# Hybrid diffusion backbone on eight cores: the first pass's tokens, ring weights and output projection move into the mixers' last steps, and the second mask moves ahead of the first division

### Which function is being tuned?

```python
for l in range(DEPTH):                       # DEPTH = 2, D_MODEL = 1024
    h_ctx = modulate(rmsnorm(xc, norm1_g[l]), csh1, csc1)
    y_ctx, ctx_states = token_mixers(h_ctx @ w_in[l], *layer_params, zero_states(Bsz))
    h_lat = modulate(rmsnorm(x, norm1_g[l]), sh1, sc1)
    y_lat, _ = token_mixers(h_lat @ w_in[l], *layer_params, ctx_states)
    x = x + g1 * (y_lat @ w_out[l])
    x = x + g2 * sq_relu_mlp(modulate(rmsnorm(x, norm2_g[l]), sh2, sc2), mlp_w1[l], mlp_w2[l])
    if l < DEPTH - 1:
        xc = xc + cg1 * (y_ctx @ w_out[l])
        xc = xc + cg2 * sq_relu_mlp(modulate(rmsnorm(xc, norm2_g[l]), csh2, csc2), mlp_w1[l], mlp_w2[l])
return rmsnorm(x, final_g)

def token_mixers(...):                       # three head groups, both directions
    # A) RG-LRU: conv, gates, scan   (2 blocks of 128 channels)
    # B) GLA, chunked                (3 pairs of heads)
    # C) mLSTM, chunked              (3 pairs of heads); per chunk:
    num = einsum(w, v) + einsum(e_in, q, C_prev)
    den = maximum(abs(sum(w) + e_in * (q . n_prev)), exp(-m_row))
    h = num / den
    ...
    y = head_rmsnorm(y_raw, head_norm_g) * gate
    return y, states
```

### What does the change do?

- XT of pass 0 is loaded at step 33 of the mixers, once the output of chunk 24 is done and the last state scan; the first ring weights wait for the same instead of `ended`. XT of pass 1 is still loaded at `ended`. For that XT0, the ring and H2 are laid out in SBUF over tiles that are dead by then, and H2 becomes eight tiles.
- Pass 0's output projection (8 blocks k of 128 output channels, two token ranges each) is issued in the loop: in layer 0 blocks 0-2, 3-5 and 6-7 at the ends of steps 36, 37 and 38; in layer 1 blocks 0-3 and 4-7 at the ends of steps 37 and 38. It uses banks 0, 1, 2 and 7 now, as the mixers' other work does. VectorE's residual adds stand at the ends of the same steps.
- In every step with four tiles the scores of the second half stand ahead of the first half's values on TensorE, and the second mask ahead of the first division and of the gating of the chunk before on VectorE.

No matmul, byte or elementwise operation is added or removed. The diff without blank lines and without the moved bodies of `out_proj` and `taken` and the renaming `H2[:, k, ...]` to `H2[k][:, ...]`:

```diff
@@ -232,18 +232,25 @@
         return PRM[:, l, o + i:o + i + 1]
+    h2_off = R
     at[0] = R
-    H2_, h2_off = tile('H2', 8 * 768, BF16); H2 = v3(H2_, 768)
-    A1X, _ = tile('A1X', 8 * 768, BF16)
+    H2 = [tile('H2%d' % k, 768, BF16)[0] for k in range(6)]
+
+    at[0] = R + 10624
+    XT0_, _ = tile('XT0', 8 * 768)
     RING = [tile('RING%d' % i, 4096, BF16)[0] for i in range(NR)]
-    XT1_, _ = tile('XT1', 8 * 768)
+    EARLY = at[0]
+    H2 += [tile('H2%d' % k, 768, BF16)[0] for k in range(6, 8)]
     TM = [tile('TM%d' % i, 512)[0] for i in range(2)]
     TN = [tile('TN%d' % i, 512)[0] for i in range(2)]
+    A1X, _ = tile('A1X', 8 * 768, BF16)
+    XT1_, _ = tile('XT1', 8 * 768)
+    XT = [v3(XT0_, 768), v3(XT1_, 768)]
+    MIXEND = R + 109568
+    assert at[0] <= MIXEND
+    at[0] = MIXEND
+    WO_, wo_off = tile('WO', 8 * D, BF16); WO = v3(WO_, D)
     RS, _ = tile('RS', 768)
-    XT0_, _ = tile('XT0', 8 * 768)
-    XT = [v3(XT0_, 768), v3(XT1_, 768)]
-    MIXEND = at[0]
-    WO_, wo_off = tile('WO', 8 * D, BF16); WO = v3(WO_, D)
     A1Y = [tile('A1Y%d' % i, 24 * 768, BF16, BUF[i][1])[0] for i in range(2)]
     LASTB = v3(tile('LASTB', 4 * T, F32, BUF[(DEPTH - 1 + 1) % 2][1])[0], T // 2)
...
@@ -292,9 +299,11 @@
             else:
                 VW.append(tile('VW%d' % i, NCH * 260, BF16, qoff)[0].rearrange('p (t d h f) -> p t d h f', d=2, h=2, f=65))
         GV.append(v3(tile('GV%d' % i, T, BF16)[0], 128))
-    GU = [tile('GU%d' % d, 65 * NCH)[0] for d in range(2)]
-    GDF = [tile('GDF%d' % d, 65 * NCH)[0] for d in range(2)]
-    GPL = [tile('GPL%d' % d, 512)[0] for d in range(2)]
+        if i == 0:
+            GU = [tile('GU%d' % d, 65 * NCH)[0] for d in range(2)]
+            GDF = [tile('GDF%d' % d, 65 * NCH)[0] for d in range(2)]
+            GPL = [tile('GPL%d' % d, 512)[0] for d in range(2)]
+            assert at[0] >= EARLY
     gen_off = at[0]
     GEN = [[tile('GEN%d%d' % (i, d), 512, BF16)[0] for d in range(2)] for i in range(2)]
     GEP = [[tile('GEP%d%d' % (i, d), 512, BF16)[0] for d in range(2)] for i in range(2)]
...
@@ -371,6 +380,21 @@
         return g_at.at('y', l, NF - 1)
+    def early(e, l):
+
+        e.wait_ge(*out_done(l, NF - 6))
+        e.wait_ge(*v_at.at('s', l, NG - 1, 1))
+
+    def first_ready(l):
+
+        return NF - 5 + (1 if l == 0 else 2)
+
+    def early_blocks(l, n):
+
+        k = n - first_ready(l) - LAG - 2
+        m = 3 if l == 0 else 4
+        return range(k * m, min(8, (k + 1) * m)) if k >= 0 else []
+
     def out_done(l, n):
         return pe_at.at('o', l, n, len(tiles_of(n % 5)) - 1)
...
@@ -403,7 +427,7 @@
         unit = 0
         for l in range(DEPTH):
-            e.wait_ge(*ended(l))
+            early(e, l)
             e.wait_ge(*d_bg[l].at(NU - 1))
             for p in range(len(PASSES[l])):
                 ns = len(PASSES[l][p][2])
...
@@ -725,6 +749,16 @@
                 e.wait_ge(*a_at.at('sq', l, n))
                 chain(ps(b, w), [(BLK64, GSQ[:, 0:w])]).then_inc(*pe_at.up('hn', l, n))
+            passes = PASSES[l]
+
+            def out_proj(p, ks):
+                subs = passes[p][2]
+                for k in ks:
+                    for s, (t0, n, _) in enumerate(subs):
+                        b = RING_AT[(k * len(subs) + s) % 4]
+                        take(b, v_mlp, 'xo', l, p, k, s)
+                        chain(ps(b * 512, n), [(WO[:, g, k * 128:(k + 1) * 128], Y[:, g, t0:t0 + n]) for g in range(8)]).then_inc(*pe_mlp.up('op', l, p, k, s))
+
             for n in range(NF + LAG + 1):
                 on = n - LAG
                 nt = len(tiles_of(on % 5)) if 0 <= on < NF else 0
...
@@ -739,12 +773,12 @@
                     turned_out(on - 1)
                 if 0 <= n - 1 < NF:
                     projected('k', n - 1, (v_at, 'kd', l, n - 1) if is_gla(n - 1) else (a_at, 'kc', l, n - 1))
+                if nt > 2:
+                    scored(on, 1)
                 if nt:
                     po(on, 0)
                 if 0 <= on - 1 < NF:
                     normed(on - 1)
-                if nt > 2:
-                    scored(on, 1)
                 if 0 <= n - 2 < NF:
                     turned_keys(n - 2)
                 if 0 <= n - 1 < NF:
...
@@ -758,23 +792,19 @@
                         projected('g', m, (a_at, 'g', l, m))
                 if 0 <= n - 1 < NF:
                     values(n - 1)
-
-
...
+                ks = early_blocks(l, n)
+                if ks:
+                    if ks[0] == 0:
+                        e.wait_ge(*d_wo.at(l, 1))
+                        e.wait_ge(*g_at.at('y', l, first_ready(l)))
+                    out_proj(0, ks)
             def sums2(p):
                 for s, (t0, n, _) in enumerate(passes[p][2]):
                     o = t0 - passes[p][0]
                     e.wait_ge(*a_mlp.at('sq2', l, p, s))
                     take(s, a_mlp, 'ln2', l, p, s)
-                    chain(ps(s * 512, n), [(ONESb, H2[:, k, o:o + n]) for k in range(8)]).then_inc(*pe_mlp.up('s2', l, p, s))
+                    chain(ps(s * 512, n), [(ONESb, H2[k][:, o:o + n]) for k in range(8)]).then_inc(*pe_mlp.up('s2', l, p, s))
             def after(p, f):
...
@@ -795,9 +825,6 @@
                             inst = e.transpose(ps(b * 512 + q * 128, 128), XT[p % 2][:, half * 4 + q, j * 128:(j + 1) * 128], IDf)
                         inst.then_inc(*pe_fin.up(p, j, half))
-            e.wait_ge(*d_wo.at(l, 1))
-            e.wait_ge(*ended(l))
-            out_proj(0, range(8))
             sums2(0)
             for p, (p0, pn, subs) in enumerate(passes):
                 ns = len(subs)
...
@@ -1184,6 +1211,18 @@
                 tt(MG, MG, mb, ALU.subtract)
                 tt(MP, MP, mb, ALU.subtract).then_inc(*v_at.up('mf', l))
+            passes = PASSES[l]
+
+            def taken(p, ks):
+                subs = passes[p][2]
+                for k in ks:
+                    for s, (t0, n, s_) in enumerate(subs):
+                        x = XT[p % 2][:, k, t0 - passes[p][0]:t0 - passes[p][0] + n]
+                        e.wait_ge(*pe_mlp.at('op', l, p, k, s))
+                        if k == 0 and s == 0:
+                            e.wait_ge(*d_xt[p % 2].at(l, p))
+                        stt(x, ps(RING_AT[(k * len(subs) + s) % 4] * 512, n), MOD[:, l, 16 + k, s_:s_ + 1], x, ALU.mult, ALU.add).then_inc(*v_mlp.up('xo', l, p, k, s))
+
             for n in range(NF + LAG + 1):
                 on = n - LAG
                 nt = len(tiles_of(on % 5)) if 0 <= on < NF else 0
...
@@ -1199,30 +1238,19 @@
                     {2: gate_inputs, 4: gate_maxima, 6: gate_scan, 8: gate_exponents}[n]()
                 if 0 <= n - 1 < NF and is_gla(n - 1):
                     keys(n - 1)
+                if nt > 2:
+                    masked(on, 1)
                 if nt and not is_gla(on):
                     divided(on, 0)
                 if 0 <= on - 1 < NF and not is_gla(on - 1):
                     gated(on - 1)
-                if nt > 2:
-                    masked(on, 1)
                 if 0 <= n - 1 < NF and is_gla(n - 1):
                     queries(n - 1)
                 if nt > 2 and not is_gla(on):
                     divided(on, 1)
                 if n % 5 == 1 and 0 <= n - 6 < NF:
                     states((n - 6) // 5)
-
-
...
+                taken(0, early_blocks(l, n))
             def scaled(key, p, s, k, A):
...
@@ -1259,7 +1287,6 @@
                     e.wait_ge(*a_fin.at('rs', p, j))
                     stt(OT[j % 2], OT[j % 2], SS[:, 2 + j % 2:3 + j % 2], FG, ALU.mult, ALU.mult).then_inc(*v_fin.up('y', p, j))
-            taken(0, range(8))
             norm2(0)
             for p, (p0, pn, subs) in enumerate(passes):
                 ns = len(subs)
...
@@ -1535,8 +1562,21 @@
                 act(MG, MG, AF.Exp)
                 act(MP, MP, AF.Exp).then_inc(*a_at.up('mw', l))
+            passes = PASSES[l]
+
+            def tokens(p):
+                t0, n, _ = passes[p]
+                e.dma_start(out=XT[p][:, :, 0:n], in_=xs_d[:, :, t0:t0 + n]).then_inc(*d_xt[p].landed(l, p))
+
             for n in range(NF + LAG + 1):
                 on = n - LAG
+                if n == NF + 3:
+                    early(e, l)
+                    if l > 0:
+                        e.wait_ge(*d_sp[0].at(l - 1, 0))
+                        e.wait_ge(*d_sp[1].at(l - 1, 1))
+                        e.wait_ge(*d_sp[0].at(l - 1, 2))
+                    tokens(0)
                 if 0 <= n - 2 < NF and is_gla(n - 2):
                     value_copy(n - 2)
                 if n < 15:
...
@@ -1656,13 +1694,7 @@
             e.wait_ge(*ended(l))
-            if l > 0:
-                e.wait_ge(*d_sp[0].at(l - 1, 0))
-                e.wait_ge(*d_sp[1].at(l - 1, 1))
-                e.wait_ge(*d_sp[0].at(l - 1, 2))
-            for p in range(2):
-                t0, n, _ = passes[p]
```

(7 more changed lines are left out.)

### What does the profiler show before the change?

The page is one execution under the profiler, slowest core; times in us unless marked ns, Lnnn a source line. Parts: engine busy times, 40 slices in busy tenths (PEclk is TensorE's granted clock), DMA queues, the critical chain, the costliest instruction groups (busy, mean ns, idle before and its releaser), DMA issues.

```text
span 2656.7 us, 42614 instructions; the slowest of 8 cores (2636.3 to 2656.7 us)
## 1 busy us (share of the span) xinstructions
PE 2070.2 (78%) x14718; PEld 1181.5 (44%) x14718; DVE 1121.2 (42%) x1870; ACT 1048.1 (39%) x2018; POOL 392.0 (15%) x443
## 2 busy tenths in 40 slices
PE   4466418998865799999998722799886599999996
PEld 3132104555432456666654301455543256665543
DVE  5242365644552432442421246574455342252342
ACT  1353467854331422432521456784332241241230
POOL 0123430222221000000001243022222000000000
PEclk8688558999966899999999955999996799999998
DMA  8997548444314121442444105646310322234252
GB/s 208 216 115 111 79 44 100 49 49 51 46 17 143 61 100 64 143 143 80 143 116 95 17 0 59 84 51 76 46 24 17 151 80 80 81 127 143 95 191 79
DMA packets 173726, 237.43 MB, mean 89 GB/s; under 512 B 66192, under 2 KB 141008, under 8 KB 161232
## 3 DMA queue, kind: packets, MB, share of 16 engines
q0 software_dynamic: 141968, 87.25, 25.9%
q1 hardware_dynamic: 22192, 120.19, 13.5%
q10 hardware_dynamic: 9360, 27.26, 2.8%
HBM read 285.76 MB, written 60.82 MB: 130 GB/s over the span
## 4 chain that ended last, share of the span: by engine, by line
PE 67%; DVE 10%; ACT 8%; issue 7%; DMA 5%; POOL 3%; DVEq 0%; ACTq 0%; POOLq 0%; SPq 0%
PE psum L432 42%; PE psum L830 18%; ACT BUF L1296 2%; DMA AW<-ada_w 2%; DMA XT<-xs 2%; POOL E L1756 1%; PE psum L651 1%; ACT E L1296 1%; DVE GSC L847 1%; ACT GRS L1296 1%; PE psum L685 1%; DMA ST<-x 1%; DVE GPL L858 1%; DVE IM L858 1%; DVE XC L855 1%
## 5 line engine op out<-in xcount | busy, mean ns | idle before, releaser
L432 PE MATMUL psum<-H,RING 128*128 128x384 bf16 (+2 forms) x2816 | 480.0, 333 | 21.9 <-ACT H L1296 21.9
L432 PEld LDWEIGHTS psum<-H,RING 128*128 128x128 bf16 x2816 | 276.8, 98 | 220.5 <-issue 29.0
L830 PE MATMUL psum<-A1Y,RING 128*128 128x384 bf16 (+2 forms) x2112 | 359.3, 331 | 6.2 <-DVE XT L855 6.2
L855 DVE SCALAR_TENSOR_TENSOR XT<-psum,MOD,XT 128x384 f32<-128x384 f32 (+2 forms) x176 | 103.9, 626 | 507.3 <-PE psum L830 403.3
L1296 ACT ACTIVATE TM<-psum 128x384 f32<-128x384 f32 (+2 forms) x352 | 176.1, 501 | 298.2 <-PE psum L432 148.3
L830 PEld LDWEIGHTS psum<-A1Y,RING 128*128 128x128 bf16 x2112 | 206.2, 98 | 156.7 <-issue 11.5
L847 DVE TENSOR_TENSOR A1Y<-TM 128x384 bf16<-128x384 f32 (+2 forms) x264 | 149.7, 571 | 190.0 <-ACT TM L1296 189.4
L847 DVE TENSOR_TENSOR GSC<-psum,CB 128x1024 bf16<-128x1024 f32 x108 | 131.9, 1222 | 203.9 <-PE psum L631 123.8
L1296 ACT ACTIVATE H<-XT 128x384 bf16<-128x384 f32 (+2 forms) x88 | 42.5, 526 | 302.2 <-DVE XT L855 302.2
L432 PE MATMUL psum<-BUF,WO 128*128 128x384 bf16 (+2 forms) x704 | 128.9, 347 | 38.1 <-DVE XT L855 31.6
L830 PE MATMUL psum<-A1X,RING 128*128 128x384 bf16 (+2 forms) x704 | 121.7, 331 | 0.0
(11 more groups left out here) (218 smaller groups left out, 3272.6 us busy)
## 6 DMA issues: line engine op xcount, KB each, us to landing
RING<-w1s SPq DMA_DIRECT2D x48, 1024.0 KB, 4.9
RING<-w2s SPq DMA_DIRECT2D x48, 1024.0 KB, 5.0
AW<-ada_w POOLq DMA_DIRECT2D x24, 1024.0 KB, 16.2
w1s<-mlp_w POOLq DMA_DIRECT2D x16, 1024.0 KB, 51.9
w2s<-mlp_w POOLq DMA_DIRECT2D x16, 1024.0 KB, 13.5
XT<-xs ACTq DMA_DIRECT2D x5, 3072.0 KB, 25.7
xs<-XT ACTq DMA_DIRECT2D x3, 3072.0 KB, 12.0
ST<-x SPq DMA_DIRECT2D x16, 512.0 KB, 5.5
```

What stands on the lines that cost most here:

```text
L432: inst = e.matmul(out, lhsT=lhsT, rhs=rhs, start=(i == 0), stop=(i == len(pairs) - 1))
L830: inst = e.matmul(ps(b * 512, n), lhsT=v3(RING[i % NR], 256)[:, f % 16, kt * 128:(kt + 1) * 128], rhs=a1t(l, f, t0 - p0, n), start=(f == 0 ...
L855: return e.scalar_tensor_tensor(out=out, in0=in0, scalar=sc, in1=in1, op0=op0, op1=op1)
```

### How long did it take before?

| | |
|---|---|
| time, median of 3 (fastest) | 2654.76 us (2653.83) |
| profiled execution, its time / span of the slowest core | 2658.3 / 2656.7 us |
| spans of the 8 cores | 2636.3 to 2656.7 us |
| PE, DVE, ACT, POOL busy | 78%, 42%, 39%, 15% |
| chain that ended last: PE L432, PE L830 | 42%, 18% |
| chain: DMA XT<-xs | 2% |

### What was predicted before the run?

Where the change acts, chains of small waits, not one busy engine, were taken to bound the kernel. 2654.8 - 22 - 14 + 10 = 2629 us, with a lifted clock 2627 us, range 2602 to 2647.

### Did it help?

About level: a run takes 0.23% less time than it did.

| | before | changed |
|---|---|---|
| time, median of 20 | 2655.78 us | 2651.22 us |
| ratio, 95% interval | | 0.9977 (0.9967 to 0.9986) |
| profiled execution, its time / span of the slowest core | 2658.3 / 2656.7 us | 2642.4 / 2640.8 us |

The change gains about 6 us (0.0023 x 2655.8), a fifth of the 28 us that were forecast. In some executions of every kernel the cores of one die or of both show a lower granted clock and take longer: medians here count them, ratios leave them out. The profiled execution was the changed kernel's fastest, so its span flatters it; in what follows stretches are compared, each as the mean of the 8 cores of a profiled execution.

The account below looks back on a forecast made before the run.

Parts of the forecast that it names:

- The moves: Drain: XT wait goes, output projection partly fills small gaps; norm starts 22 us earlier in layer 0, 14 in layer 1.
- The swap in the drain: Drain: first values wait behind second scores, second half's banks free later; about 1 us for each full step.
- The swap in the fuller steps: Fuller steps: gating behind a 1.21 us mask delays the q projection's bank; about 0.7 us in some 14 steps.
- the prediction's own worst case: Bursts wholly at half clock (41 us a layer) and swap over 1 us in all 24 full mLSTM steps: about 2662 us.
- The clock: Whole kernel: denser work should lift the clock, so slightly less time, 2627 instead of 2629 us.

### Why was the prediction wrong?

The prediction was 2627 us, from three terms: the load and the output projection moved into the drain bring some 46 us (36 us net, with 10 us of the swap's cost in the drain counted in), the swap of scores and masks costs 10 us in the drain and 10 us in the fuller steps. It took the swap's cost for about half of what it is.

**The main cause.** The swap costs 36 us and eats up most of the 42 us that the moves bring. With the order of scores and masks put back and all else as changed, the kernel took 2613.7 us, 0.9842 (0.9823 to 0.9861) of the kernel before; with the swap 0.9977 (0.9967 to 0.9986). The stretches of the traces, means of 8 cores, hold 33 of the 36 us. The mixers, from the first decay matmul to the last gate projections, take 374.8 and 374.5 us in the two layers with the swap and 362.0 and 362.5 us without. The drain with the norm, from there to the MLP's matmuls, takes 111.2 and 101.8 us with it and 107.2 and 97.5 us without.

**The moves: right.** It was forecast that the wait of 25.66 and 19.55 us for XT goes and that the output projection is partly hidden behind the drain's small waits. Without the swap the forecast comes to about 27 us in layer 0 and 19 us in layer 1; drain and norm were 24.4 and 23.0 us shorter. The sum, 46 against 47.4 us, is better than its parts, which missed to opposite sides: that is luck. By the time of the kernel the moves are worth 42 us; a part of the difference is lost in the MLP (below). The bursts of 48 matmuls were put at 8 to 12 us and took 9.2 and 9.3 us.

**The swap in the drain: right, and a little too high.** It was put at 1 us for each of five full steps in a layer; 4.0 and 4.3 us were measured. The forecast reason holds: the two halves share the banks of the scores. Before, while VectorE masks the first half, TensorE zeroes the value banks and runs the state matmuls; after, the second half's scores stand first, have to wait until the mask has read the bank, and hold those back. The timeline of the kernel before, in a drain step on core 7 (start us, us, engine line operation [idle before <-releaser]; the matmuls on IDf, CB and ZB, GS, VW and QC are in this order the transposition, the zeroing, the state matmuls, the masked values and the scores; the operation into GSC is the mask, the first one into MDN begins the division):

```profile
803.61 0.64 PE L669 MATMUL psum<-CB,ZB 128*128 128x260 bf16 x2
803.92 1.22 DVE L847 TENSOR_TENSOR GSC<-psum,CB 128x1024 bf16<-128x1024 f32 x1 [1.84 <-PE psum L693]
...
804.18 0.63 PE L679 MATMUL psum<-GS,QC 64*128 64x65 bf16 x8
...
805.29 0.60 PE L685 MATMUL psum<-VW,GSC 128*128 128x65 bf16 x8 [0.48 <-DVE GSC L847]
...
806.07 0.17 DVE L847 TENSOR_TENSOR MDN<-psum,MP 128x8 f32<-128x8 f32 x1 [0.92 <-PE psum L685]
```

The changed kernel on core 3:

```profile
801.61 1.23 DVE L874 TENSOR_TENSOR GSC<-psum,CB 128x1024 bf16<-128x1024 f32 x1 [1.84 <-PE psum L717]
...
803.09 0.40 PE L651 MATMUL psum<-QC,KC 64*128 64x128 bf16 x4 [1.58 <-DVE GSC L874]
...
803.42 0.61 PE L693 MATMUL psum<-CB,ZB 128*128 128x260 bf16 x2
803.66 1.23 DVE L874 TENSOR_TENSOR GSC<-psum,CB 128x1024 bf16<-128x1024 f32 x1 [0.83 <-PE psum L651]
...
803.96 0.63 PE L703 MATMUL psum<-GS,QC 64*128 64x65 bf16 x8
...
804.53 0.62 PE L709 MATMUL psum<-VW,GSC 128*128 128x65 bf16 x8
...
805.33 0.17 DVE L874 TENSOR_TENSOR MDN<-psum,MP 128x8 f32<-128x8 f32 x1 [0.44 <-PE psum L709]
```

From the start of the mask to the first division it was 2.15 us and is 3.72 us. A part comes back, as the second mask starts 2.05 us after the first, where it was 4.33 us: 0.8 to 0.9 us of the 1.57 us is left per step. With the scores put between the state matmuls and the masked ones, on the kernel before, layer 0's drain and norm took 132.1 us against 131.6 us before and 139.7 us with the scores ahead of all.

**The swap in the fuller steps: the step that failed.** The prediction charged 0.7 us to some 14 full mLSTM steps, 10 us over both layers, for VectorE's order alone: the gating comes behind a mask and frees the q projection's bank later. It charged nothing to TensorE's order in these steps and nothing to the GLA steps. Measured, the term is 12.8 and 12.0 us in the two layers, 25 us. Two things were wrong in it.

First, the engine. The wait that it named did grow: over the ten steps before the last gate projections TensorE idled 13.1 us ahead of the q projections in each layer before and 15.8 us with the change, 2.7 us more where 4.9 us were charged (7 steps of 0.7 us in a layer). But 2.1 of these 2.7 us are there with TensorE's part of the swap alone and VectorE in the old order. That kernel took 1.0184 of the time before (1.0165 to 1.0204), and its mixers were 14.6 and 11.8 us longer. In a step whose k projection has 256 tokens the drain's fault is seen again. The kernel before, core 0:

```profile
664.74 1.03 PE L432 MATMUL psum<-BUF,WB1k 128*128 128x256 bf16 x8
664.92 1.22 DVE L847 TENSOR_TENSOR GSC<-psum,CB 128x1024 bf16<-128x1024 f32 x1 [1.61 <-PE psum L693]
...
665.61 0.39 PE L669 MATMUL psum<-CB,ZB 128*128 128x260 bf16 x2
669.65 1.86 PE L432 MATMUL psum<-BUF,WB1q 128*128 128x256 bf16 x8 [1.68 <-DVE GZ L855]
```

The changed kernel, core 0, the same step:

```profile
674.69 1.03 PE L456 MATMUL psum<-BUF,WB1k 128*128 128x256 bf16 x8
...
676.34 0.29 PE L651 MATMUL psum<-QC,KC 64*128 64x128 bf16 x4 [0.62 <-DVE GSC L874]
...
676.56 0.40 PE L693 MATMUL psum<-CB,ZB 128*128 128x260 bf16 x2
...
680.73 1.86 PE L456 MATMUL psum<-BUF,WB1q 128*128 128x256 bf16 x8 [2.40 <-DVE GZ L882]
```

The k projection ends, the scores wait 0.62 us for the mask, the zeroing starts 1.87 instead of 0.87 us after the k projection's start, and the q projection 6.04 instead of 4.91 us after it.

Second, the GLA steps were left out, because VectorE's order costs nothing there. TensorE's does. The gate projections stand in six groups, five steps apart. From the second to the third and from there to the fourth, where all outputs are GLA chunks, layer 0 takes 57.7 and 60.2 us in the changed kernel against 56.1 and 57.5 us before; with VectorE's part alone it is 56.1 and 57.3 us, with TensorE's part alone 57.8 and 60.5 us. Taken with the interval before them and against the kernel with the moves alone, 5.1 and 4.9 us of the 12.8 and 12.0 us are lost in these steps. The rest, some 15 us in both layers, is 1.1 us for each of the 14 full mLSTM steps where 0.7 us was charged.

In the GLA steps two things cost, as TensorE's idle time in those three intervals of layer 0 shows (means of 8 cores). Ahead of scores it goes from 0 to 2.1 us, as they wait for the mask. Ahead of the matmuls that update the states it goes from 12.7 to 16.0 us. The second stands further behind: the sums of squares now come behind the scores, and ScalarE works on those sums (GRS) before it copies the keys (GKT, KC) that the updates need. The kernel before, core 0, from the sums of squares on:

```profile
582.73 0.28 PE L432 MATMUL psum<-GSQ,CB 128*128 128x256 bf16 x1
...
583.16 0.47 ACT L1296 ACTIVATE GRS<-psum,EPSC 128x256 f32<-128x256 f32 x1 [4.62 <-PE psum L432]
...
585.58 0.30 PE L603 MATMUL psum<-VW,GKT 128*64 128x130 bf16 x4 [0.18 <-issue]
```

The changed kernel, the same step:

```profile
586.33 0.28 PE L456 MATMUL psum<-GSQ,CB 128*128 128x256 bf16 x1
...
586.77 0.47 ACT L1323 ACTIVATE GRS<-psum,EPSC 128x256 f32<-128x256 f32 x1 [5.05 <-PE psum L456]
...
589.22 0.75 PE L627 MATMUL psum<-VW,GKT 128*64 128x130 bf16 x8 [0.65 <-ACT KC L1323]
```

The step's first scores start at 579.38 and 582.55 us. From there the sums start after 3.35 and now 3.78 us, ScalarE's work on them after 3.78 and 4.22 us, and the updates after 6.20 and 6.67 us.

**What the prediction's own worst case said.** It named, as the strongest way to a slower kernel, a swap that costs over 1 us in all 24 full mLSTM steps together with bursts wholly at half clock, 2662 us. The first half of this came true, and the GLA steps came on top; the second didn't.

**VectorE's order.** It isn't free by itself: alone, with the second scores left behind the first values, it took 1.0156 (1.0102 to 1.0210), since the first division then waits for a mask that waits for late scores, and the waits ahead of the q projections grew from 13.1 to 22.1 us. Together the two parts cost 0.9977 / 0.9842 = 1.0137, less than TensorE's part alone; against VectorE's alone the intervals touch. In the drain step of the changed kernel above, the second mask runs while TensorE still works on the first values, and the division starts 0.44 us after that mask's end; but the scores have held the values back by then.

**The clock.** It was hoped that denser work lifts it. In the mixers of layer 0, against the kernel with the moves alone, TensorE's idle time went from 52.4 to 62.1 us, its busy time from 309.6 to 312.7 us and the mean granted clock from 0.933 to 0.922 (means of 8 cores). So three quarters of the loss there are waiting and one quarter is slower matmuls. In the last two intervals between gate projections, where the mLSTM steps are, it is about half and half: 4.4 us more idle and 4.0 us more busy time, at a granted clock of 0.88 instead of 0.92 and 0.91.

**A smaller cost that was not seen.** The output projection now uses bank 7 in all passes, and in the later passes, inside the MLP, that is a bank in which the MLP's second matmul accumulates. That matmul's idle time before it went from 6.2 to 9.6 us, and back to 6.2 us when the later passes used banks 0 to 3 again. The time of the slowest core didn't resolve it (2611.2 against 2613.7 us).

What stays open is how the 0.7% that the scores between the state matmuls and the values still cost is shared. In the GLA steps it isn't the division, which they don't have: TensorE's idle time ahead of the updates is 16.0 us there too, as with the scores ahead of everything. In the mLSTM steps the later first division, the later sums of squares and the q projection behind them were not told apart.

### What carries over to other kernels?

When two halves of a step share a buffer, work of the second half that needs the buffer free doesn't belong ahead of work of the first half that needs nothing. Here the scores waited 1.58 us for the mask, and the zeroing and the state matmuls, which could have run in that time, came behind them. Count a reordering in every loop step that it touches, not only in those where both engines' orders matter, and price it for each engine apart. When a change bundles a large move with a small reordering, run them apart: here the reordering had eaten six sevenths of the gain.

### What was not expected of the hardware?

Dense work brought the clock back fast enough that the bursts paid little for the slow drain ahead of them. On core 3 of the changed kernel the granted clock was 0.50 in the 34.5 us before the first burst, 0.53 in the 2.5 us that follow its start and 1.00 in the rest of it (columns: window, length, busy time and count of PE, PEld, DVE, ACT and POOL, PEclk, DMA share, GB/s):

```profile
785.00:819.50 34.50, 18.39 (x162) 9.22 (x161) 18.31 (x35) 7.01 (x12) 8.31 (x10) 0.50 0.51 184
819.50:822.00 2.50, 2.50 (x13) 1.48 (x11) 1.50 (x5) 0.00 (x0) 0.46 (x2) 0.53 0.01 3
822.00:828.50 6.50, 6.50 (x39) 3.54 (x38) 2.58 (x5) 0.00 (x0) 0.66 (x1) 1.00 0.00 0
```

The last burst, 1.5 us behind the second, ran wholly at 1.00 (32 matmuls in 5.36 us). Its window, and the three bursts in the timeline:

```profile
845.40:852.50 7.10, 6.09 (x38) 3.50 (x36) 3.23 (x6) 3.55 (x9) 2.75 (x3) 1.00 0.09 17
```

```profile
819.40 9.17 PE L456 MATMUL psum<-BUF,WO 128*128 128x256 bf16 x48
...
836.15 9.32 PE L456 MATMUL psum<-BUF,WO 128*128 128x256 bf16 x48
...
847.02 5.36 PE L456 MATMUL psum<-BUF,WO 128*128 128x256 bf16 x32
```

At half clock the 128 matmuls of a layer would have taken the 41 us that the prediction named as its worst case, an estimate; they took 9.2, 9.3 and 5.4 us, 24 us in all.
